# Taps of a depthwise convolution divided anew over three engines, and gate products moved between two attention heads

### What does this kernel compute?

```python
def diff_attention_mixer(...):                 # 8 heads, two softmaxes each
    q, k, v, z = h @ w_q, h @ w_k, h @ w_v, h @ w_z
    ...
    return (rms_norm(o, subln_g) * (1 - lambda_init) * silu(z)) @ w_out

def conformer_conv_mixer(h, w_in, dw_w, dw_b, ln_g, ln_b, w_out):
    a, g, z = jnp.split(h @ w_in, 3, axis=-1)
    y = a * jax.nn.sigmoid(g)
    y = depthwise_conv_centered(y, dw_w, dw_b)         # 31 taps per channel
    y = jax.nn.silu(layer_norm(y, ln_g, ln_b))
    return (y * jax.nn.silu(z)) @ w_out

x = layer_norm(DEEPNORM_ALPHA * x + gate * out, ln_g[i], ln_b[i])     # after each layer
```

### Which lines change?

Of the 31 taps VectorE gets 15, GpSimd 9 and ScalarE 7 in the first tile, and 2, 17 and 12 in the others. GpSimd's eight pieces of `x1`, two behind each of its first four products, now stand behind all eight. The gate products of attention are divided four and four, in other PSUM banks, and the last head has an order of its own on VectorE.

```diff
-EARLY_Z = 3
+EARLY_Z = 4
-LAST_Z = [(), (3,), (4,), (5, 6, 7)]
-LAST_COPIES = [(), (3,), (4,), (5, 6, 7)]
+EARLY_Z_BANK = (6, 5, 6, 5)
+LATE_Z_BANK = {4: 6, 5: 7, 6: 7, 7: 6}
+LAST_Z = [(), (4,), (), (5, 6, 7)]
+LAST_COPIES = [(), (4,), (), (5, 6, 7)]
...
         def late_z_psum(t):
-            return ps[:, 7 - t % 2, 0:WIN]
+            return ps[:, LATE_Z_BANK[t], 0:WIN]
...
         def early_z(t):
-            pe.wait_ge(*((v_copied, 6) if t == 0 else (z_done, t)))
-            window_product(ps[:, 6, 0:WIN], ("z", t), h_win).then_inc(z_ready, 1)
+            pe.wait_ge(*((v_copied, 6), (q_copied, 2), (z_done, 1), (z_done, 2))[t])
+            window_product(ps[:, EARLY_Z_BANK[t], 0:WIN], ("z", t), h_win).then_inc(z_ready, 1)
...
                     pe.wait_ge(q_copied, h)
+                    if h == 2:
+                        pe.wait_ge(z_done, EARLY_Z)
...
-                attend(g, lambda: early_z(0), lambda: early_z(1), lambda: early_z(2))
+                attend(g, lambda: early_z(0), lambda: early_z(1), lambda: (early_z(2), early_z(3)))
...
-                    pe.wait_ge(z_done, t - 1)
+                    pe.wait_ge(z_done, t if LATE_Z_BANK[t] == LATE_Z_BANK[t - 1] else t - 1)
...
             filler(h, 2)
+            if h == 1:
+                early_gate(EARLY_Z - 1)
...
             maximum(g, 0)
+            if h == HEADS:
+                maximum(g, 1)
+                norm(g - 1)
+                weigh(g, 0)
+                maximum(g, 2)
+                maximum(g, 3)
+                difference(g, 0)
+                weigh(g, 1)
+                difference(g, 1)
+                copy_transposed(g, 1)
+                copy_transposed(g, 3)
+                break
...
-    TAPS_DVE, TAPS_POOL, TAPS_ACT = 5, 14, 12
-    FIRST_ACT = TAPS_DVE + TAPS_POOL
-    MEAN_SLOT = FIRST_ACT + TAPS_ACT
-    SIGMOID_AFTER = 7
+    TAPS_DVE = (15,) + (2,) * (KT - 1)
+    FIRST_ACT = (24,) + (19,) * (KT - 1)
+    MEAN_SLOT = CONF_KW
+    SIGMOID_AFTER = 5
...
-            for j in range(TAPS_ACT):
-                k = FIRST_ACT + j
+            for j, k in enumerate(range(FIRST_ACT[t], CONF_KW)):
...
-            tap_product(nc.gpsimd, t, TAPS_DVE, TAPS_POOL).then_inc(pool_done, 1)
-            if t < HALF:
-                for kt in (2 * t, 2 * t + 1):
-                    nc.gpsimd.tensor_scalar(x1[:, kt, :], res[:, kt, CENTRE], cols[:, AGAIN, kt:kt + 1],
-                                            cols[:, ABIAS, kt:kt + 1], ALU.mult, ALU.add).then_inc(x1_done, 1)
+            tap_product(nc.gpsimd, t, TAPS_DVE[t], FIRST_ACT[t] - TAPS_DVE[t]).then_inc(pool_done, 1)
+        for kt in range(KT):
+            nc.gpsimd.tensor_scalar(x1[:, kt, :], res[:, kt, CENTRE], cols[:, AGAIN, kt:kt + 1],
+                                    cols[:, ABIAS, kt:kt + 1], ALU.mult, ALU.add).then_inc(x1_done, 1)
...
-            tap_product(nc.vector, ct, 0, TAPS_DVE).then_inc(mult_done, 1)
+            tap_product(nc.vector, ct, 0, TAPS_DVE[ct]).then_inc(mult_done, 1)
```

More of the change, by code:

```diff
@@ L673, in root, with early_gate @@
                                  scale=RMS_SHRINK).then_inc(std_done, 1)
+        def early_gate(t):
+            act.wait_ge(z_ready, t + 1)
+            nc.scalar.activation(keep.og[:, EARLY_Z + t, :], ps[:, EARLY_Z_BANK[t], 0:WIN],
+                                 ACT.Silu).then_inc(z_done, 1)
         def filler(h, f):
@@ L679, in filler @@
             else:
-                act.wait_ge(z_ready, f + 1)
-                nc.scalar.activation(keep.og[:, EARLY_Z + f, :], ps[:, 6, 0:WIN],
-                                     ACT.Silu).then_inc(z_done, 1)
+                early_gate(f)
         act.wait_ge(c_in, 16)
@@ L986, in on_vector @@
             difference(g, 1)
[L987 to L992, removed]
+            key_rope(h)
+            key_add(h)
+            if g == 0:
+                copy_transposed(g, 1)
+            query_rope(h)
             if g > 0:
                 copy_transposed(g, 1)
-            if h < HEADS:
-                key_low(h)
-                query_low(h)
+            key_low(h)
+            query_low(h)
             copy_transposed(g, 3)
@@ L1015, in conformer, with act_taps @@
     HALF = KT // 2
-    TAPS_DVE, TAPS_POOL, TAPS_ACT = 5, 14, 12
-    FIRST_ACT = TAPS_DVE + TAPS_POOL
-    MEAN_SLOT = FIRST_ACT + TAPS_ACT
-    SIGMOID_AFTER = 7
+    TAPS_DVE = (15,) + (2,) * (KT - 1)
+    FIRST_ACT = (24,) + (19,) * (KT - 1)
+    MEAN_SLOT = CONF_KW
+    SIGMOID_AFTER = 5
+    def act_taps(tiles):
+        return sum(CONF_KW - FIRST_ACT[t] for t in range(tiles))
     CENTRE = slice(PAD, PAD + OWN)
@@ L1595, in glu @@
             if ct >= 2:
-                dve.wait_ge(prod_done, (ct - 1) * TAPS_ACT)
+                dve.wait_ge(prod_done, act_taps(ct - 1))
                 dve.wait_ge(mult_done, ct - 1)
@@ L1619, in on_vector @@
             dve.wait_ge(mult_done, ct + 1)
-            dve.wait_ge(prod_done, (ct + 1) * TAPS_ACT)
+            dve.wait_ge(prod_done, act_taps(ct + 1))
             dve.wait_ge(pool_done, ct + 1)
```

### What did one profiled run look like?

How to read it: one execution, slowest core, us unless ns; L and a number is a source line. 1 busy time by engine, 2 the same in 40 slices (tenths; PEclk the granted TensorE clock), 3 DMA queues, 4 the chain that set the end, 5 groups by cost and what they waited for, 6 DMA issues and landing times. The chain is left out here.

```text
span 492.0 us, 7904 instructions; the slowest of 8 cores (485.4 to 492.0 us)
## 1 busy us (share of the span) xinstructions
PE 458.8 (93%) x3148; PEld 419.4 (85%) x3148; DVE 333.4 (68%) x480; ACT 241.5 (49%) x428; POOL 126.5 (26%) x101
## 2 busy tenths in 40 slices
PE   7598999997899999999999999999999899998692
PEld 4598899886679989989988988988999899998692
DVE  2737665677678578598667858845756346899944
ACT  2635562253626524544554562552456327788532
POOL 0310501111411111151111133011102226997223
PEclk9999999998989999999999999999999999999998
DMA  7999960240694020249120038302117476876301
GB/s 221 337 329 335 281 209 39 85 129 0 170 287 144 1 85 1 94 145 319 44 85 2 1 128 297 132 1 87 44 46 276 173 264 195 273 221 208 124 1 43
DMA packets 20920, 72.04 MB, mean 146 GB/s; under 512 B 2706, under 2 KB 4114, under 8 KB 20756
## 3 DMA queue, kind: packets, MB, share of 16 engines
q1 hardware_dynamic: 20884, 71.54, 44.3%
HBM read 71.01 MB, written 0.52 MB: 145 GB/s over the span
## 5 line engine op out<-in xcount | busy, mean ns | idle before, releaser
L347 PE MATMUL keep_ps<-at_wv_hi,at_h_hi 128*128 128x256 f32 x320 | 92.0, 288 | 0.0
L347 PE MATMUL keep_ps<-at_wv_lo,at_h_hi 128*128 128x256 f32 x320 | 90.3, 282 | 0.0
L347 PE MATMUL keep_ps<-at_wv_hi,at_h_lo 128*128 128x256 f32 x320 | 90.3, 282 | 0.0
L838 DVE TENSOR_REDUCE at_peak<-keep_ps 79x1 f32<-79x1280 f32 x32 | 47.5, 1485 | 57.8 <-PE keep_ps L387 57.8
L648 ACT ACTIVATE at_prob<-keep_ps,at_peak 79x1280 f32<-79x1280 f32 x32 | 42.4, 1326 | 84.3 <-DVE at_peak L838 48.9
L347 PEld LDWEIGHTS keep_ps<-at_wv_hi,at_h_lo 128*128 128x128 f32 x320 | 61.8, 193 | 0.0
L347 PEld LDWEIGHTS keep_ps<-at_wv_hi,at_h_hi 128*128 128x128 f32 x320 | 60.7, 190 | 0.3
L347 PEld LDWEIGHTS keep_ps<-at_wv_lo,at_h_hi 128*128 128x128 f32 x320 | 60.7, 190 | 0.0
L770 POOL TENSOR_SCALAR at_prob<-at_prob,at_weight 79x1280 f32<-79x1280 f32 x16 | 21.4, 1335 | 148.9 <-DVE at_weight L847 148.7
L338 PE MATMUL keep_ps<-at_h_hi,at_wk_hi 128*128 128x512 f32 (+1 forms) x192 | 50.5, 372 | 7.0 <-issue 4.6
L338 PE MATMUL keep_ps<-at_h_lo,at_wk_hi 128*128 128x512 f32 (+1 forms) x192 | 48.9, 364 | 0.0
(11 more groups left out here) (199 smaller groups left out, 843.5 us busy)
## 6 DMA issues: line engine op xcount, KB each, us to landing
cf_unit<-in_w_f SPq DMA_DIRECT2D x40, 512.0 KB, 4.6
at_unit<-in_mod_t SPq DMA_DIRECT2D x32, 512.0 KB, 7.0
at_unit<-in_w_f SPq DMA_DIRECT2D x16, 512.0 KB, 3.8
sx_x<-in_x_t SPq DMA_DIRECT2D x8, 640.0 KB, 15.5
at_kv_raw<-in_w_k SPq DMA_DIRECT2D x8, 512.0 KB, 7.6
at_kv_raw<-in_w_v SPq DMA_DIRECT2D x8, 512.0 KB, 4.8
at_unit<-in_w_scale SPq DMA_DIRECT2D x6, 512.0 KB, 15.8
at_unit<-in_w_shift SPq DMA_DIRECT2D x4, 512.0 KB, 15.5
```

The lines of the kernel that those rows point to most:

```text
L347: last = nc.tensor.matmul(out, h[:, kt, tok], w[:, kt // 4, cols], start=(kt == 0 and part == 0), stop=(kt == KT - 1 and part == 2))
L838: nc.vector.tensor_reduce(peak[0:QROWS, s:s + 1], score_banks(g, s), AX.X, ALU.max, negate=True).then_inc(peak_done, 1)
```

### What were the times without the change?

| what | us |
| --- | --- |
| median of 3 runs | 494.27 (492.68 to 494.77) |
| the profiled execution, its own time | 493.88 |
| its span, slowest core (all cores) | 492.0 (485.4 to 492.0) |
| TensorE, VectorE, ScalarE, GpSimd busy | 458.8, 333.4, 241.5, 126.5 |
| first and last sum of the convolution start (VectorE) | 419.71, 457.43 |
| VectorE's sums in the convolution, 8 in all | 17.1 + 17.6 |
| GpSimd's tap products, 8 in all | 31.7 |

### Faster or slower?

Run time stayed within half a per cent, down by 0.42%.

| | before | after |
| --- | --- | --- |
| median of 20 runs, us | 494.38 | 491.2 |
| ratio of the times, after to before | | 0.9958, 95% interval 0.994 to 0.9975 |
| the profiled execution, its own time, us | 493.88 | 491.85 |
| span of the slowest core, us (all cores) | 492.0 (485.4 to 492.0) | 489.8 (482.8 to 489.8) |

The kernel became 0.42% faster, about 2.1 us (1.2 to 3.0), where 4.4 us were forecast. (The medians leave nothing out; the ratio compares undisturbed runs.)

A forecast was written before the change was run, and what follows sets the result against it. VectorE, summing tiles without idling, was taken to set the convolution's end. Convolution 3.3 us, last head 1.1 and first head 0 made 494.3 minus 4.4, 489.9 us, with 487.4 to 492.6 eight times in ten.

The forecast's parts named there:

- The convolution: Forecast to gain 3.3 us together: 2.7 us from a shorter pitch and 0.6 us from an earlier first sum.
- The pitch of the tiles: Convolution, one sum to the next: from 5.39 us to 5.0 us, giving back seven times 0.39, 2.7 us.
- lower bound of 4.85 us: Convolution: the pitch VectorE alone would allow, with two taps taking 0.4 us instead of 0.83 for five.
- The first tile: Convolution: GpSimd's nine taps, stretched from 2.5 to perhaps 3.6 us beside VectorE's fifteen, let the sum start 0.6 us earlier.
- The residual pieces: Convolution: GpSimd's pieces were to go where GpSimd idles; no separate gain was given.
- The last head: Attention: one TensorE product less and VectorE's second maximum earlier, against about 1.6 us idle; 1.1 of 2.3 us kept.
- The first head: Attention: idle 2.37 us and the half-speed 4.09 us product go, but TensorE waits in the next head; counted 0.
- The strongest way to the other side: Convolution: 17-tap products stretch to 5.7 us, pitch 5.8, losing 2.9 us; less last head's 1.1, ends at 496.1 us.

### Why was the prediction wrong in its size?

The direction was forecast and the size was not: 4.4 us forecast, 2.1 us measured (ratio 0.9958, 0.994 to 0.9975). The median of 491.2 us lies within the range given, 487.4 to 492.6 us, but that range was wide enough to hold a gain of half the size, and of the chances the largest, 0.77, stood on more than 0.5% where 0.42% came. The main cause is in the convolution: VectorE's product of two operands in SBUF (the core's on-chip memory) does not run while GpSimd's product runs, so what VectorE gave up to GpSimd lengthened the one chain that both form. The convolution gave 1.0 us instead of 3.3. The terms measured one by one give 2.4 us, or 3.1 with the first two heads, so that the whole is known to about 1 us.

- **The pitch of the tiles, from one sum to the next, was forecast as 5.0 us and was 5.22** (36.55 us for seven, 37.72 before). This is the step that failed. It took VectorE's product of two taps as 0.4 us and laid it beside GpSimd's 4.7 us, with a little for stretching. (Its lower bound of 4.85 us for VectorE alone does not follow from its own terms: 5.39 less the 0.43 us saved is 4.96.) In the changed kernel that product took 0.90 us, because it waited for the end of GpSimd's and then still needed 0.27 us, and only the gated input behind it let GpSimd go on. A steady tile is the sum 4.66 + 0.6 us and not the larger of two. With GpSimd's taps held at 17 and only VectorE's number changed, at ScalarE's cost or gain, a steady tile took 4.62 us with no tap on VectorE, 5.25 with two and 5.65 with five; with none the whole kernel ran at 0.9885 of before (0.9841 to 0.9929), 487.16 us. The slowest core of the kernel before had shown the wait: VectorE's product of five taps took 0.92 to 1.07 us in the four tiles where GpSimd still ran, and 0.81 to 0.82 in the three where it did not. The Trainium skill, SBUF — State Buffer, section "SBUF: two separate sides", states this as a rule: the port pair that VectorE and GpSimd share is an exclusive lock, held for a whole instruction, and a VectorE operation with two SBUF inputs needs it against a GpSimd operation that reads SBUF. The trace agrees in both halves: the product waited (0.90 against 0.41 us), while the gated input, one of whose operands lies in PSUM, kept its 0.31 us beside a running GpSimd in the kernel without VectorE's taps.

- **The first tile, forecast 0.6 us earlier, came 0.17 us later** (5.26 us from the gated input to the first sum, 5.09 before). GpSimd's nine taps were to stretch from 2.5 to 3.6 us beside VectorE's fifteen. They took about 4.5 us (two products together 9.17 us, the second some 4.65), which is VectorE's 2.16 and their own 2.4, one after the other. The kernel before had shown it already: GpSimd's first product of 14 taps took 4.41 us beside 0.83 us of VectorE's, and 3.87 alone. The prediction read these 0.5 us as a stretch, where they were most of VectorE's product.

- **The residual pieces, forecast without a price of their own, carried 0.67 us.** Moved behind GpSimd's products and with the old division of taps, they alone brought the time from the first to the last sum from 37.72 to 37.05 us. They no longer delayed GpSimd's product into VectorE's, which took 0.82 us where it had taken 1.07. The new division of taps, the heart of the change, brought 0.50 us, and none of it in the steady tiles: three of them took 5.16 us each with the pieces moved and the old division, and 5.25 with the new one.

- **The last head, forecast 1.1 us, gave 1.55** (20.37 us instead of 21.92 on all cores). The mechanism was right: one gate product less (2.3 us), maxima earlier, and a wait for the copy out of the shared bank, 1.29 us where 1.6 were forecast. What the earlier maxima give had no price of its own in the forecast; the trace shows that TensorE's wait of 0.78 us for VectorE before the transposes went.

- **The first head, forecast as nothing, gave 0.8 us net in these profiles.** The idle 2.37 us and the half-speed product (4.09 us at a granted clock of 0.62) went, the head became 1.8 us shorter, and the next head became 1.1 us longer in the mean of eight cores (40.76 to 41.83 us), but it differs from core to core by up to 4 us. TensorE waits there as forecast, behind VectorE's wait for modulation weights: for 2.5 us on 5 of 8 cores, where 2 of 8 had such a wait before. The wait did not eat up the whole gain. With the attention part of the change alone the first was again 1.8 us shorter and the second 1.7 us longer, so the net gain of these two heads is between 0 and 1 us and not settled better by these runs.

- **Against the gain** stand 0.2 us between the last sum and the end. On some cores TensorE came out of the wait for the last sum at half speed. That this goes with the change is not shown: it is on 3 of 8 cores before and 6 of 8 after, but also on 6 of 8 with the residual pieces moved alone and on 4 of 8 without taps on VectorE.

The strongest way to the other side had VectorE's traffic stretch every 17-tap product by some 1 us, for a loss of 2.9 us in the convolution. It had the right two engines, but the wrong one waiting: in a steady tile GpSimd kept its 4.66 us, and VectorE waited.

### What carries over to other kernels?

When VectorE and GpSimd both read two operands from SBUF, add their durations in every stage in which one waits for the other, instead of taking the larger: here 4.66 + 0.6 us in a steady tile, and 2.16 + 2.4 in the first. Look for VectorE lines of one form with two durations: the longer one that ends just behind a GpSimd line is a wait counted as busy time. Before moving more of such work to GpSimd, try giving VectorE's rest to ScalarE: 14 taps there and none on VectorE, in all tiles but the first, brought this kernel to 0.9885 of before (0.9841 to 0.9929), against 0.9958 (0.994 to 0.9975) with the change as it stands. Whether it would also help to write the gated input ahead of VectorE's taps, so that GpSimd is released sooner, was not run.

### What did the runs show of the hardware?

A GpSimd product of 128x2176 elements took 4.66 us and one of 128x1792 took 3.87, about 2.05 ns for an element of each partition more. GpSimd waits as well: two of its residual pieces, which read one operand of 128x128, took 1.45 us where VectorE's five-tap product ran beside them, and 0.87 where none did. VectorE's sum over 31 terms, which reads one operand, took 4.27 to 4.29 us in the convolution of every run, whether GpSimd worked on 14 taps or on 17 beside it. A wait of about 2.7 us on TensorE was followed by full speed on one core and by half on another. After the change, the slowest core, with the granted clock in the last columns:
```profile
core 2: us, PE busy (x) PEld busy (x) DVE busy (x) ACT busy (x) POOL busy (x), PEclk, DMA share, GB/s
459.00:460.00 1.00, 1.00 (x5) 0.96 (x6) 0.50 (x2) 0.23 (x1) 0.00 (x0) 0.65 0.10 41
460.00:465.00 5.00, 5.00 (x35) 5.00 (x34) 4.28 (x12) 3.90 (x8) 2.27 (x3) 0.73 0.01 2
```
and another core of the same execution over the same work:
```profile
core 0: us, PE busy (x) PEld busy (x) DVE busy (x) ACT busy (x) POOL busy (x), PEclk, DMA share, GB/s
456.00:461.00 5.00, 4.65 (x38) 4.44 (x39) 4.14 (x11) 3.76 (x9) 1.54 (x2) 1.00 0.03 10
```
A granted clock of 0.65 or 0.73 in a stretch is a mix of the two levels, 1.2 and 2.4 GHz. It cost the first of the two cores 1.1 us: 5.92 us from the end of the last sum to the first product with the last weights against 4.81. Both had waited 2.7 us before it, so the length of that wait alone does not tell which one it will be.
